# Attention masks as a matmul of the identity with a constant tile, in place of GpSimd's affine_select

## The edit

The bank of each head is first written by a matmul of the identity (128 rows) with `BIAS`, which holds 0 where a score is kept and -1e30 where it is masked, for the previous and the own key block; the scores are accumulated on it. The exponential of a masked score is then zero, and GpSimd's `mask` is gone with its semaphore. The values wait for ScalarE's exponentials directly. `BIAS` is loaded once, by the second DMA of GpSimd's queue. GpSimd waits for the first exponentials of a pass only before it issues the loads of that pass.

```diff
+    kk, qq = np.arange(128)[:, None], np.arange(128)[None, :]
+    c["bias"] = np.concatenate([np.where(kk >= qq, 0.0, -1e30), np.where(kk <= qq, 0.0, -1e30)], 1).astype(np.float32)
...
+    bias_d = din("bias", [128, 256])
...
+    BIAS = at("BIAS", A0 + 44160, [128, 2, 128], BF16)
...
     def scores(e, it, bi):
...
+        if it == 0 and bi == 0:
+            e.wait_ge(d_bias, 16)
+        kbs = key_blocks(it, bi)
         for hh in range(4):
-            for ki, kb in enumerate(key_blocks(it, bi)):
+            e.matmul(PSALL[:, hh, 0:128 * len(kbs)], lhsT=ident[:],
+                     rhs=BIAS[:, 2 - len(kbs):2, :].rearrange("p k q -> p (k q)"), start=True, stop=False)
+            for ki, kb in enumerate(kbs):
                 for half in range(2):
                     ins = e.matmul(PSALL[:, hh, ki * 128:(ki + 1) * 128],
...
-                                   start=(half == 0), stop=(half == 1), tile_position=(32 * hh, 0))
+                                   start=False, stop=(half == 1 and kb == bi), tile_position=(32 * hh, 0))
...
     def values(e, it, bi):
...
-        e.wait_ge(g_sel, n_masks[it, bi])
+        e.wait_ge(a_exp, 16 * it + bi + 1)
...
     def pool_program(e):
         e.dma_start(out=ident[:], in_=ident_d).then_inc(d_ident, 16)
+        e.dma_start(out=BIAS[:], in_=bias_d.rearrange("p (k q) -> p k q", k=2)).then_inc(d_bias, 16)
...
         for it in range(6):
             for bi in range(16):
-                mask(e, it, bi)
                 if it < 5:
                     for u in units(bi):
                         if u < 16 and u % 2:
                             rope_add(e, it + 1, u // 2)
+
                 if bi == 0:
+                    e.wait_ge(a_exp, 16 * it + 1)
                     if it < 4:
                         load_qkv(it + 2)
                     copies(it)
...
-    def mask(e, it, bi):
-        e.wait_ge(a_exp, 16 * it + bi + 1)
-        for ki, kb in enumerate(key_blocks(it, bi)):
-            pv = PB[bi % 2][:, :, ki, :]
-            sg = 1 if kb == bi else -1
-            e.affine_select(out=pv, in_=pv, pattern=[[0, 4], [sg, 128]], base=0, channel_multiplier=-sg,
-                            compare_op=ALU.is_ge, fill=0.0).then_inc(g_sel, 1)
```

More of the change, by code:

```diff
@@ L215, in build_program @@
     d_wqkv = sems("d_wqkv", 2)
+    d_bias = sem("d_bias")
     d_wu, d_wv0 = sem("d_wu"), sem("d_wv0")
@@ L230, in build_program @@
     p_v, a_vev = sem("p_v"), sem("a_vev")
-    p_qk, a_exp, g_sel, p_pv, v_acc = sem("p_qk"), sem("a_exp"), sem("g_sel"), sem("p_pv"), sem("v_acc")
+    p_qk, a_exp, p_pv, v_acc = sem("p_qk"), sem("a_exp"), sem("p_pv"), sem("v_acc")
     a_nln, a_nexp, v_norm = sem("a_nln"), sem("a_nexp"), sem("v_norm")
@@ L256, in key_blocks @@
         return ([blk - 1] if blk % nb else []) + [blk]
[L258 to L263, removed]
     def units(bi):
@@ L1625, in _shared_inputs @@
     lnt = np.ascontiguousarray(np.tile(lnt, (128, 1)))
-    sh = {"ident": c["ident"], "cosT": c["cosT"], "sinT": c["sinT"], "ssmc": c["ssmc"], "ssmp": ssmp, "ddg": ddg,
+    sh = {"ident": c["ident"], "bias": c["bias"], "cosT": c["cosT"], "sinT": c["sinT"], "ssmc": c["ssmc"], "ssmp": ssmp, "ddg": ddg,
           "bgate": bgate, "lnt": lnt}
```

## The computation

```python
scores = einsum("bnqrhd,bnkrhd->bnrhqk", qb, kw) / math.sqrt(dh)     # kw: the previous and the own block of 128 keys
dist = BLOCK + a_idx - c_idx                                         # a_idx 0..127, c_idx 0..255
valid = (dist >= 0) & (dist <= back) & (key_sub >= 0)
scores = jnp.where(valid[None, :, None, None], scores, NEG_INF)      # -1e30
probs = jnp.exp(scores - logsumexp(scores))
out = einsum("bnrhqk,bnkrhd->bnqrhd", probs, vw)
```

## The kernel as it stood

| | |
|---|---|
| time, 3 runs | 1496.2 us median, 1397.56 lowest, 1499.06 highest |
| the profiled execution | 1399.32 us, span 1397.8 us on its slowest core |
| TensorE busy | 1184.9 us, 85% of the span |
| VectorE, ScalarE, GpSimd busy | 682.5, 417.9 and 363.0 us |
| mean granted TensorE clock | 0.922 to 0.932 over the cores |
| attention blocks | 128.6 us (first score) to about 510 us (last value matmul) |
| stretch 400 to 460 us: TensorE, VectorE, ScalarE, GpSimd busy | 55.3, 38.9, 19.3 and 29.7 us of 60 |

### One profiled run, no edit

How to read it: one execution, slowest core, us unless ns; L and a number is a source line. 1 busy time by engine, 2 the same in 40 slices (tenths; PEclk the granted TensorE clock), 3 DMA queues, 4 the chain that set the end, 5 groups by cost and what they waited for, 6 DMA issues and landing times.

```text
span 1397.8 us, 20613 instructions; the slowest of 8 cores (1382.9 to 1397.8 us)
## 1 busy us (share of the span) xinstructions
PE 1184.9 (85%) x7427; PEld 611.8 (44%) x7528; DVE 682.5 (49%) x954; ACT 417.9 (30%) x534; POOL 363.0 (26%) x369
## 2 busy tenths in 40 slices
PE   4788878888689962449999998799999999999994
PEld 4554464635365621224444443344444444444442
DVE  5777739495757546452235553454241142133123
ACT  4561242425432324213223342224121112112111
POOL 4205535343545420002222525123030020011002
PEclk9999999999899955569999999899999999999997
DMA  9746959395908293894224535438254226325002
GB/s 162 163 133 144 122 111 125 71 132 113 124 17 93 64 162 110 219 307 138 101 93 141 195 115 193 173 131 291 85 198 151 89 99 233 121 70 201 31 16 76
DMA packets 44371, 185.59 MB, mean 133 GB/s; under 512 B 5392, under 2 KB 16400, under 8 KB 33808
## 3 DMA queue, kind: packets, MB, share of 16 engines
q0 software_dynamic: 14848, 66.62, 27.3%
q1 hardware_dynamic: 29424, 117.64, 25.1%
HBM read 193.73 MB, written 58.70 MB: 181 GB/s over the span
## 4 chain that ended last, share of the span: by engine, by line
PE 72%; DMA 8%; DVE 8%; issue 5%; ACT 4%; POOL 3%; DVEq 0%; POOLq 0%; ACTq 0%; SPq 0%
PE ps L1054 22%; PE ps L1073 11%; PE ps L767 9%; PE ps L983 8%; PE ps L813 5%; PE ps L1023 3%; DMA EQ<-escr 3%; DMA MQ<-mscr 2%; PE ps L868 2%; PE ps L993 2%; PE ps L998 2%; DMA xin<-x 2%; PE ps L781 2%; PE ps L799 2%; PE ps L968 2%
## 5 line engine op out<-in xcount | busy, mean ns | idle before, releaser
L1054 PE MATMUL ps<-xT,WF 128*128 128x512 bf16 x1379 | 305.9, 381 | 2.0 <-issue 0.4
L1054 PEld LDWEIGHTS ps<-xT,WF 128*128 128x128 bf16 x1408 | 138.3, 98 | 168.8 <-issue 5.5
L767 PE MATMUL ps<-xT,WB 128*128 128x512 bf16 x737 | 184.3, 396 | 3.5 <-issue 1.5
L692 DVE TENSOR_TENSOR AT<-ps,SG 128x512 bf16<-128x512 f32 x88 | 60.9, 692 | 211.9 <-PE ps L1054 200.7
L1073 PE MATMUL ps<-Wdn,AT 128*128 128x512 bf16 x689 | 153.1, 382 | 5.8 <-DVE AT L692 3.4
L1422 POOL TENSOR_TENSOR PRE<-PRE,LN 128x1024 f32<-128x1024 f32 x16 | 37.5, 2343 | 362.0 <-DVE PRE L677 362.0
L1364 POOL TENSOR_SCALAR_AFFINE_SELECT PB<-PB 128x512 bf16<-128x512 bf16 x150 | 101.5, 694 | 111.4 <-ACT PB L1109 111.4
L1109 ACT ACTIVATE PB<-ps 128x512 bf16<-128x512 f32 (+1 forms) x96 | 80.1, 835 | 160.2 <-PE ps L781 159.5
L1266 ACT ACTIVATE SG<-ps 128x512 f32<-128x512 f32 x88 | 52.5, 597 | 223.3 <-PE ps L1054 217.9
L983 PE MATMUL ps<-xT,WG 128*128 128x512 bf16 x505 | 114.9, 379 | 0.4
L767 PEld LDWEIGHTS ps<-xT,WB 128*128 128x128 bf16 x768 | 73.2, 101 | 83.9 <-issue 16.1
(11 more groups left out here) (163 smaller groups left out, 1429.5 us busy)
## 6 DMA issues: line engine op xcount, KB each, us to landing
WF<-ffb SPq DMA_DIRECT2D x44, 1024.0 KB, 6.5
WG<-gtb SPq DMA_DIRECT2D x24, 512.0 KB, 3.4
ffb<-w_ff POOLq DMA_DIRECT2D x11, 1024.0 KB, 41.8
MQ<-mscr SPq DMA_DIRECT2D x4, 2560.0 KB, 22.3
XJ<-x POOLq DMA_DIRECT2D x16, 512.0 KB, 3.6
hscr<-HT POOLq DMA_DIRECT2D x16, 512.0 KB, 3.8
XJ<-hscr SPq DMA_DIRECT2D x16, 512.0 KB, 4.1
out<-PRE POOLq DMA_DIRECT2D x16, 512.0 KB, 3.2
```

The source lines that it names most:

```text
L692: e.tensor_tensor(out=AT[:, f, :], in0=PS[1 + 2 * (f % 2)], in1=SG[:], op=ALU.mult).then_inc(v_at, 1)
L767: ins = e.matmul(PS[bank], lhsT=WB[it % 2][:, kt, off:off + 128], rhs=xT[:, kt, tc * 512:(tc + 1) * 512], start=(kt == 0), stop=(kt == NKT ...
L1054: ins = e.matmul(PS[2 * (f % 2) + which], lhsT=WF[kk % NWS][:, kt, which, (f % 2) * 128:(f % 2) * 128 + 128], rhs=xT[:, kt, qt * 512:(qt + ...
```

## On the chip

The kernel now needs 13.0% more time.

The changed kernel takes 1581.84 us (median of 4 runs: 1580.39, 1581.37, 1582.32 and 1795.86) beside 1397.56 and 1400.24 us of the kernel before. The ratio is 1.1304 with a 95% interval of 1.1272 to 1.1337: it is slower by 13%, some 182 us. The times of 1496.2, 1499.06 and 1795.86 us come from a slower state of the chip, in which one die or both run at a lower clock, and are left out of the ratio.

What follows compares the result with a forecast made beforehand. TensorE was taken to bound the attention stage. Added TensorE work +42, mask waits -30 and the constant's load +1 gave +13 us; -3 for shorter waits left +10 on 1398: 1408 us, range 1390 to 1438.

Steps and rivals of the forecast that it cites:

- a full-height matmul between the heads should end that, for up to 0.28 and 0.09 us more: Score matmuls on TensorE: identities between heads end their overlap, up to 0.28 or 0.09 us more a block, 17 us.
- the prediction had 42: TensorE's added cost through the fifth pass: identities 30 us and lost overlap 17 us, of whose 47 us 42 were counted.
- the columns of the identities: Identity matmuls on TensorE: 0.44 us a block with two key blocks, 0.22 with one, 30 us in all.
- the prediction's rival: Switches between 32-row and full-height weights drain the array, 0.1 us eight times a block: 1455 us; slower by over 2%: 0.19.
- The sixth pass runs beneath the load of EQ: Sixth pass, no projections: its longer loop costs little, since EQ's load holds the next stage for 41.40 us.
- the 33 that were counted: Masks gone: about 30 us of TensorE's waits before the value matmuls return, plus 3 us of shorter DVE and GpSimd waits.
- the 1 us that the prediction gave it: Load of the mask constant ahead of x: costs about 1 us, an estimate.

## Afterwards

### Why the prediction was wrong

The forecast was no change within 2%, 1408 us in a range from 1390 to 1438. The kernel took 1581.84 us.

**The main cause.** The score matmuls of a head are 32 rows high, and those of the four heads lie in four row groups. In the kernel before they ran side by side: sixteen took 0.60 us. The change puts a full-height matmul in front of every head, and the heads then run one after another, 0.57 us for the four matmuls of each. With all four identities of a block first and the scores behind them, the same matmuls and the same masks, the kernel took 1402.3 us. With no identities at all, but a wait between the heads, it took 1576.57 us. So most of the 182 us is the lost overlap, not the masks in PSUM.

**The step that failed: "a full-height matmul between the heads should end that, for up to 0.28 and 0.09 us more".** The step named the mechanism and then mis-sized its term: it allowed 17 us for the lost overlap, and that part came to about 104 us. It priced a score matmul of 32 rows like a full-height matmul in a row of others: 55 ns for 128 columns, so 0.88 us for sixteen. One head alone took about 80 ns a matmul at dilation 1, 142 at dilation 4 and 300 at dilation 16:

```profile
214.10 0.33 PE ps L785 x4
214.42 0.22 PE ps L781
...
599.87 0.57 PE ps L785 x4
600.44 0.21 PE ps L781
...
634.44 0.60 PE ps L785 x2
```

These are lines of three chains of the changed kernel, in the passes of dilation 1, 4 and 16. That sixteen took less than sixteen times 55 ns was read as a small overlap at the seams of the heads. It was nearly a full one: 4 x 0.57 = 2.28 us of matmuls in 0.60. The kernel before had a row that spoke against 55 ns, eight score matmuls (L781 there) at dilation 16:

```profile
296.73 0.62 PE ps L781 x8
```

Side by side they took more than the 0.44 us that 55 ns give for eight one after another. The Trainium skill, page "TensorE: Matmul & The Clock Gate", section "Part 3: Packing small matmuls — row/col tiling", says that a weight load overlaps a running matmul only where its row group differs, and that four row groups gave 3.07 times the speed of one. The trace agrees in that four row groups are much faster than one, by more than that figure: 2.28 / 0.60 = 3.8 times at dilation 4. The "only" doesn't hold for full-height matmuls here: in the kernel before sixteen of 256 columns took 1.76 us, and weight loads were busy for 1.53 us of it. Why a 32-row matmul alone in its row group takes longer than 55 ns was not shown by any run.

**The sum again, first five passes.** Scores and identities of a block, after less before, by the chains:

| blocks | before, us | after, us | added, all |
|---|---|---|---|
| 30, dilation 1, two key blocks | 0.40 | 0.11 + 3 x 0.22 + 4 x 0.33 = 2.09 | 51 |
| 24, dilation 4, two | 0.60 | 0.11 + 3 x 0.21 + 4 x 0.57 = 3.02 | 58 |
| 8, dilation 4, one | 0.35 | 0.06 + 3 x 0.16 + 4 x 0.33 = 1.86 | 12 |
| 16, dilation 16, one | 0.62 | 0.06 + 3 x 0.16 + 4 x 0.60 = 2.94 | 37 |

That is 158 us (two blocks of dilation 1 are left out), where the prediction had 42. By 110 ns for 256 columns some 30 of them are the columns of the identities, which the prediction had right. The first identity of a block adds 0.11 us, its columns alone; each of the other three adds about 0.1 us more than its columns. That is what the added switches of height cost: 0.3 us in a block and 24 us over 80 blocks. In this the prediction's rival, a drain of some 0.1 us eight times a block, was partly true, but for three times a block beyond what the kernel before had, and it was not the main part; the rest, some 104 us, is the matmuls of the heads one after another.

**The clock, which the prediction left out.** The projections, untouched by the change, took 205.2 + 104.2 = 309.4 us in the changed kernel and 183.2 + 98.2 = 281.4 us with the identities first: 28 us more for the same matmuls. Three stretches of the changed kernel (from and to, the length, busy PE, PEld, DVE, ACT and POOL, then the granted clock):

```profile
311.10:314.30 3.20, 3.20 (x23) 1.74 (x21) 0.00 (x0) 0.60 (x1) 0.00 (x0) 0.97 0.00 0
314.33:317.60 3.27, 3.27 (x17) 2.57 (x17) 0.00 (x0) 0.00 (x0) 0.00 (x0) 0.51 0.00 0
317.64:319.80 2.16, 2.16 (x26) 2.16 (x24) 1.18 (x1) 1.52 (x2) 0.00 (x0) 1.00 0.00 0
```

The first is a block's scores, head by head, the second the projection behind it. The projection runs at 0.51, that is the level of 1.2 GHz, though TensorE had been busy all the time before; it takes 3.3 us in place of 1.8. The first five passes as a whole, in the order before, after, identities first:

```profile
128.60:483.00 354.40, 303.15 (x2860) 183.38 (x2888) 233.61 (x315) 128.44 (x153) 163.85 (x194) 0.94 0.67 95
```

```profile
127.00:634.00 507.00, 491.10 (x3203) 278.74 (x3203) 233.66 (x315) 129.69 (x153) 73.60 (x60) 0.90 0.46 66
```

```profile
128.00:488.00 360.00, 327.72 (x3200) 208.97 (x3201) 232.46 (x316) 128.75 (x152) 75.07 (x61) 0.97 0.63 95
```

The clock was 0.90 with the heads apart and 0.97 with them together. TensorE's idle time fell from 51 to 16 us: 158 + 28 - 35 = 151 us, as was measured for the five passes. That they agree to the microsecond is luck: the terms are rounded, and two blocks are left out.

**"The sixth pass runs beneath the load of EQ."** True of the kernel before, false after. Its loop went from 1.6 us to 4.2 us a block, and sixteen of them are 67 us, more than the 41.40 us of the load that were to cover them. From the issue of the load to the first use of EQ it now took 72.9 us in place of 41.7, and that gives the other 31 us. By the prediction's own prices the loop would have been longer by 0.31 us a block, and sixteen of such blocks would still have fitted beneath the load. The loop before, from one block's scores to the next one's, then the changed kernel's, from one block's first identity to the next one's:

```profile
490.62 0.68 PE L781 MATMUL ps<-Qg,Kg 32*128 32x128 bf16 x8
...
492.22 0.69 PE L781 MATMUL ps<-Qg,Kg 32*128 32x128 bf16 x8
```

```profile
641.55 0.27 PE L781 MATMUL ps<-BIAS,ident 128*128 128x128 bf16 x1 [0.35 <-ACT PB L1113]
...
645.77 0.26 PE L781 MATMUL ps<-BIAS,ident 128*128 128x128 bf16 x1 [0.35 <-ACT PB L1113]
```

**What held.** TensorE bounds the attention, and GpSimd's 101.5 us were mostly beside it. The masks' removal alone gave 19 us, not the 33 that were counted (30 of waits and 3 beside them): in the first five passes 28.3 us of waits for the masks went away, and 7.2 us came back as a longer wait for the exponentials before the scores. With the identities first the kernel pays 21 us for them and is level with the one before, ratio 1.001. What the load of the constant ahead of x costs wasn't measured by itself, and no run shows the 1 us that the prediction gave it: the first score matmul started at 127.4 us in the changed kernel and at 128.6 us before.

### What to carry to other kernels

Matmuls of 32 rows in different row groups are only cheap while nothing full-height and no wait stands between them: group them, and put the full-height ones of all heads ahead of the group. Before pricing a matmul that is inserted into such a group, divide the group's time by its number: where 128 columns come out below the stream's own price (here 37 ns against 55), they run side by side, and one alone has to be priced from a row in which one row group runs alone, not from a full-height stream. Look too for a row that the price can't give, as the 0.62 us at dilation 16 was here. Hidden work stays hidden only while it is shorter than what hides it; multiply its growth by its count.

### What the runs showed of the hardware

- A score matmul of 32 rows and 128 columns costs about 80 ns behind another of the same row group where its operands are packed, 142 ns with a stride of 4 elements in both, and 300 ns with a stride of 16, at a granted clock of 1.00 as at 0.50. Whether the weight load or the stream of the other operand pays for the stride was not separated. Side by side in four row groups sixteen take 0.40 and 0.60 us at strides 1 and 4, and eight take 0.62 us at stride 16.
- A full-height matmul between two groups of 32-row matmuls cost about 0.1 us over its columns' own time: 0.21 us of the chain with 256 columns, which cost 0.11 behind other full-height matmuls, and 0.12 us with 16 columns.
- The granted clock can fall to 0.51 behind work that the profile calls fully busy: 3.2 us of scores, one head at a time, at 0.97, were followed by 3.3 us at 0.51. With the four heads together the mean over the five passes was 0.97. The kernel with the heads kept apart by waits, and with no full-height matmul between them, had 0.89, so full-height matmuls between the heads aren't needed for it.
- Wait and signal between two matmul groups of TensorE itself cost 0.21 us (0.78 us a head against 0.57).
